# Key heads split and moved in layer 1's first stage, and eight downs put behind the last projections

### What is the reference?

```python
h = modulate(rmsnorm(x, norm1[l]), shift, scale)       # 2048 latent and 256 context tokens
z = h @ w_in[l]
k = rmsnorm(z_k.reshape(b, n, 2, 64), k_gain)          # key heads, latent ones then turned:
k = k * cos + rotate_half(k) * sin                     # 2-D rotary
v = z_v
xfour = jnp.fft.fft2(z_f, axes=(1, 3), norm="ortho").real
...
u = dwconv3(h @ w_up, conv_w)                          # conv_ffn, D_FF = 2816
a, bval = u[..., :D_FF], u[..., D_FF:]
x = x + gate * ((silu(a) * bval) @ w_down)
```

### What does the change do?

In layer 1's first stage, TensorE issues the key head of tile `ti - 3` after the last downs of tile `ti`. ScalarE does the key square and the values ahead of the shifts, the Fourier copies behind them, and the key's root one step later. VectorE's key head is split into the multiplication (`k_scaled`) and the turn (`k_turn`), with the turn ahead of the next scaling. The rotary table for tile 3 is loaded behind the first eleven Fourier tables. In both layers, the last 8 downs of the last-but-one group (tile 4) and their adds move behind the last up projections and the last hidden block.

```diff
@@ downs_of @@
+        if g == len(GROUPS) - 1:
+            where["rest"] = todo[-8:]
+            todo = todo[:-8]
@@ TensorE @@
-                head("k", l, 0, ti)            # was the end of kvf(l, ti)
...
+                    if l and ti > 2:
+                        head("k", l, 0, ti - 3)
                     if ti:
                         sums(l, 0, ti - 1)
                     if l and ti > 1:
...
+                if l:
+                    head("k", l, 0, 2)
                 sums(l, 0, 4)
                 for ti in range(3 if l else 0, 5):
                     kvf(l, ti)
+                    head("k", l, 0, ti)
...
+                for d in where["rest"]:
+                    down(l, *d)
@@ ScalarE @@
                     squares(l, 0, ti)
+                    if l and ti > 2:
+                        k_rstd(l, ti - 3)
                     if ti:
                         norm_rstd(l, 0, ti - 1)
-                        if l:
-                            shift1(l, ti - 1)
                     if l and ti > 1:
-                        kvf(l, ti - 2)
+                        k_square(l, ti - 2)
+                        v_out(l, ti - 2)
+                    if l and ti:
+                        shift1(l, ti - 1)
+                    if l and ti > 1:
+                        f_out(l, ti - 2)
+                if l:
+                    k_rstd(l, 2)
                 norm_rstd(l, 0, 4)
                 if l:
+                    k_square(l, 3)
+                    v_out(l, 3)
                     shift1(l, 4)
-                    kvf(l, 3)
-                    kvf(l, 4)
+                    f_out(l, 3)
+                    k_rstd(l, 3)
...
+                k_square(l, 4)
+                v_out(l, 4)
+                f_out(l, 4)
+                k_rstd(l, 4)
@@ VectorE @@
                         last_adds(l - 1, ti)
+                        if ti > 2:
+                            k_turn(l, ti - 3)
                         if ti:
                             scale1(l, ti - 1, 0)
+                        if ti > 1:
+                            k_scaled(l, ti - 2)
...
                 if l:
+                    k_turn(l, 2)
                     scale1(l, 4, 0)
-                    k_head(l, 3)
-                k_head(l, 4)
+                    k_scaled(l, 3)
+                    k_turn(l, 3)
+                k_scaled(l, 4)
+                k_turn(l, 4)
...
+                for d in where["rest"]:
+                    add_down(l, *d)
                 if l < DEPTH - 1:
                     vectors(l + 1)
@@ SyncE @@
-                for ti in (1, 2, 3):
+                for ti in (1, 2) if l else (1, 2, 3):
                     krope(l, ti)
...
                 for st in steps[:11]:
                     dft(l, *st)
+                if l:
+                    krope(l, 3)
                 krope(l, 4)
```

More of the change, by code:

```diff
@@ L1168, in evac, with k_square, v_out @@
                 e.activation(out=out, in_=in_, func=AF.Identity, **kw).then_inc(*up(evac_done, name, frees=[pname]))
-            def kvf(l, ti):
+            def k_square(l, ti):
                 head("k", l, 0, ti, ("kp", l, ti))
+            def v_out(l, ti):
                 t0, nt = C0[ti] // 128, CW[ti] // 128
@@ L1177, in kvf, with f_out @@
                     *up(evac_done, ("V", l, ti), frees=[("vp", l, ti)]))
+            def f_out(l, ti):
                 if ti in full_tiles(l):
@@ L1185, in kvf, with k_rstd @@
                             evac(big[:, 6 + half, c:c + 512], src[:, ::-1], ("fp", l, half, ti), ("fx", l, half, ti))
+            def k_rstd(l, ti):
                 h = ("k", l, 0, ti)
@@ L1216, in scalar_program @@
                         if ti:
-                            kvf(l, ti - 1)
-                    kvf(l, 4)
+                            k_square(l, ti - 1)
+                            v_out(l, ti - 1)
+                            f_out(l, ti - 1)
+                            k_rstd(l, ti - 1)
+                k_square(l, 4)
+                v_out(l, 4)
+                f_out(l, 4)
+                k_rstd(l, 4)
                 act.wait_ge(at("hT", l, 0, 4, 7))
@@ L1385, in scale1, with head_scaled @@
                         *up(norm_done, n, frees=[rn] if k == 7 else []))
-            def head(what, l, j, ti, pname, dst, dname):
+            def head_scaled(what, l, j, ti, pname):
                 h = (what, l, j, ti)
@@ L1394, in head, with head_turn @@
                     *up(head_done, ("y", h), frees=[pname]))
+            def head_turn(what, l, j, ti, dst, dname):
+                h = (what, l, j, ti)
+                W = CW[ti]
+                y = tb_at(("y", h), W)
                 dve.wait_ge(at("y", h), free(*tfp.prior[("t1", h)]))
@@ L1437, in last_adds, with k_scaled, k_turn @@
                     add_down(l, len(GROUPS) - 1, ti, dch)
-            def k_head(l, ti):
+            def k_scaled(l, ti):
                 if l == 0 and ti:
                     mod_block(0, late_mods(ti)[0])
-                head("k", l, 0, ti, ("kp", l, ti), KTt[:, cols(ti)], ("kT", l, 0, ti))
+                head_scaled("k", l, 0, ti, ("kp", l, ti))
+            def k_turn(l, ti):
+                head_turn("k", l, 0, ti, KTt[:, cols(ti)], ("kT", l, 0, ti))
             for blk in range(8):
@@ L1453, in vector_program @@
                         last_adds(l - 1, ti)
+                        if ti > 2:
+                            k_turn(l, ti - 3)
                         if ti:
                             scale1(l, ti - 1, 0)
+                        if ti > 1:
+                            k_scaled(l, ti - 2)
                     else:
                         scale1(l, ti, 0)
-                    if ti > (1 if l else 0):
-                        k_head(l, ti - (2 if l else 1))
-                        if l == 0:
+                        if ti:
+                            k_scaled(l, ti - 1)
+                            k_turn(l, ti - 1)
                             mod_block(0, late_mods(ti - 1)[-1])
                 if l:
+                    k_turn(l, 2)
                     scale1(l, 4, 0)
-                    k_head(l, 3)
-                k_head(l, 4)
+                    k_scaled(l, 3)
+                    k_turn(l, 3)
+                k_scaled(l, 4)
+                k_turn(l, 4)
                 if l == 0:
```

### What does the profiler show before the change?

The page is one execution under the profiler, slowest core; times in us unless marked ns, Lnnn a source line. Parts: engine busy times, 40 slices in busy tenths (PEclk is TensorE's granted clock), DMA queues, the critical chain, the costliest instruction groups (busy, mean ns, idle before and its releaser), DMA issues.

```text
span 2898.2 us, 44255 instructions; the slowest of 8 cores (2889.3 to 2898.2 us)
## 1 busy us (share of the span) xinstructions
PE 2687.4 (93%) x14156; PEld 1219.0 (42%) x14156; DVE 1829.7 (63%) x2473; ACT 1457.5 (50%) x2128; POOL 469.8 (16%) x507
## 2 busy tenths in 40 slices
PE   3798999899999899999987989999999989999996
PEld 3554333245445344555443442222444434444443
DVE  0524556555545688888896245555444569888897
ACT  5726999822224653333238369998222275333325
POOL 0101111133343200000000001111434320000000
PEclk8899999999999999999999999999999999999998
DMA  9652332021211220222101300001122122112202
GB/s 216 122 107 50 63 55 42 15 46 27 46 20 28 44 44 16 44 44 37 30 9 48 71 9 4 4 5 34 33 40 46 27 37 49 26 29 44 44 15 117
DMA packets 44158, 129.86 MB, mean 45 GB/s; under 512 B 4384, under 2 KB 5536, under 8 KB 43936
## 3 DMA queue, kind: packets, MB, share of 16 engines
q0 software_dynamic: 31264, 94.52, 19.0%
q1 hardware_dynamic: 12672, 32.50, 3.4%
HBM read 213.12 MB, written 8.39 MB: 76 GB/s over the span
## 4 chain that ended last, share of the span: by engine, by line
PE 79%; DVE 7%; ACT 6%; issue 3%; DMA 3%; POOL 1%; DVEq 0%; ACTq 0%; SPq 0%; POOLq 0%
PE ps L744 78%; ACT mreg L1265 2%; DMA big<-x 2%; DVE rs L1554 1%; ACT hT L1156 1%; ACT hT L1135 1%; DVE big L1603 1%; DVE tb L1514 1%; ACT hT L1282 0%; PE ps L832 0%; DVE tf L1547 0%; ACT L1139 0%; PE ps L1109 0%; DMA mreg<-dftl 0%; DMA ring<-wmod 0%
## 5 line engine op out<-in xcount | busy, mean ns | idle before, releaser
L744 PE MATMUL ps<-hT,ring 128*128 128x512 bf16 (+1 forms) x6416 | 1417.8, 369 | 25.4 <-ACT hT L1282 8.9
L744 PEld LDWEIGHTS ps<-hT,ring 128*128 128x128 bf16 x6416 | 627.3, 98 | 716.5 <-issue 46.4
L1265 ACT ACTIVATE mreg<-ps 128x1024 bf16<-128x1024 f32 (+1 forms) x584 | 552.5, 1034 | 41.6 <-PE ps L744 38.0
L1275 ACT ACTIVATE tb<-ps 128x512 bf16<-128x512 f32 (+1 forms) x288 | 164.4, 572 | 486.1 <-PE ps L744 469.6
L1168 ACT ACTIVATE pbuf<-ps 128x512 bf16<-128x512 f32 (+1 forms) x396 | 218.1, 569 | 351.7 <-PE ps L744 266.5
L744 PE MATMUL ps<-mreg,VA 128*128 128x512 bf16 (+1 forms) x1168 | 355.1, 386 | 8.4 <-DVE tf L1547 8.0
L1431 DVE SCALAR_TENSOR_TENSOR latT<-ps,vecs,latT 128x512 f32<-128x512 f32 x384 | 281.3, 745 | 83.9 <-PE ps L744 83.5
L1593 DVE TENSOR_TENSOR tf<-ps,tb 128x512 f32<-128x512 f32 (+1 forms) x216 | 142.7, 661 | 279.9 <-ACT tb L1275 113.3
L744 PE MATMUL ps<-big,KTt 64*128 64x512 bf16 (+1 forms) x1168 | 229.4, 387 | 36.8 <-ACT mreg L1265 28.9
L744 PE MATMUL ps<-big,mreg 128*128 128x512 bf16 (+1 forms) x864 | 230.1, 375 | 23.6 <-DVE big L1667 23.1
L1771 POOL TENSOR_TENSOR rs<-rs,tf 128x512 f32<-128x512 f32 (+1 forms) x144 | 173.7, 1206 | 387.6 <-DVE tf L1593 386.6
(11 more groups left out here) (121 smaller groups left out, 2605.1 us busy)
## 6 DMA issues: line engine op xcount, KB each, us to landing
ring<-wmod POOLq DMA_DIRECT2D x48, 512.0 KB, 6.6
ring<-win POOLq DMA_DIRECT2D x48, 512.0 KB, 7.1
ring<-wup POOLq DMA_DIRECT2D x44, 512.0 KB, 5.3
big<-x SPq DMA_DIRECT2D x4, 2048.0 KB, 19.5
out<-hT SPq DMA_DIRECT2D x4, 2048.0 KB, 7.9
big<-dftl SPq DMA_DIRECT2D x24, 256.0 KB, 9.5
mreg<-wdn POOLq DMA_DIRECT2D x24, 256.0 KB, 6.5
cbt<-wbr POOLq DMA_DIRECT2D x16, 320.0 KB, 8.3
```

The source lines that it names most:

```text
L744: ins = e.matmul(out, a, b, start=start and i == 0, stop=stop and i == n - 1)
L1265: e.activation(out=mh2_at(n)[:, :, 0:W], in_=ps[:, b0:b0 + 2, 0:W], func=AF.Exp, scale=0.125).then_inc(*up(exp_done, n, frees=[("s", l, pi ...
L1275: e.activation(out=tb_at(n, CW[ti]), in_=bank("g", l, c, ti, i)[:, 0:CW[ti]], func=AF.Sigmoid).then_inc(*up(gate_done, n, frees=[("g", l, ...
```

### How long did it take before?

| | us |
|---|---|
| median of 3 runs | 2896.38 (2895.98 to 2899.85) |
| the profiled execution's own time | 2899.86 |
| its span, slowest core (core 2) | 2898.2 |
| spans of all cores | 2889.3 to 2898.2 |
| TensorE busy | 2687.4 (93%) |
| VectorE busy | 1829.7 (63%) |
| ScalarE busy | 1457.5 (50%) |
| GpSimd busy | 469.8 (16%) |

### Did it help?

Run time went down by 0.68%.

The changed kernel took 2880.57 us (median of four runs, 2876.94 to 2883.55) against 2897.53 us before; the ratio is 0.9932, 95% interval 0.9905 to 0.9959. By the two medians it is 17.0 us faster, by the ratio 19.7 us (0.7%); the interval holds both. Executions in which the cores of a die ran at a lower granted clock are left out of all ratios and of the medians of the experiments. In the profiled executions the median span of the eight cores fell from 2893.2 to 2875.6 us.

The account below looks back on a forecast made before the run. The prediction held that where the change acts no engine is full and an order of work sets the time. It took 2896.4 - 7.5 (stage) - 3.5 (downs of both layers) = about 2885.5 us, range 2880 to 2893.

Parts of the forecast that it names:

- The slower rival: Each turn holds scaling up longer than the wait it fills, eight late adds paid twice: about 2903 us, chance 0.04.
- The downs in layer 1: End of layer 1: eight downs and adds bring the last hidden tile about 5.3 us earlier, 2 us net.
- The downs in layer 0: End of layer 0: eight downs and adds bring the last hidden tile about 5.3 us earlier, 1.5 us net.
- The stage, 7.5 us forecast: Layer 1's first stage: reordering saves 7.5 us before the folding matmuls, in terms of 1, 1.5, 3.5 and 1.5 us.
- About 1 us before tile 3's adds, from the earlier square: Layer 1's first stage: ScalarE's earlier square of the keys saves about 1 us before tile 3's adds.
- 1.5 us because those adds are no longer paced by a slow TensorE: Tile 3's adds: TensorE does the downs before the key head at full clock instead of half, saving 1.5 us.
- 3.5 us net where tile 1's head stood: From scaling's end to the next adds: 5.9 us less 0.75 for the multiplication and about 1.5 for the turn's excess.
- 1.5 us at the tail, where key squares no longer queue behind shifts: Tail of layer 1's first stage: key squares no longer wait behind shifts, saving 1.5 us.

### Why the prediction missed its range

**The main cause of the measured gain** is that VectorE's queue in layer 1's first stage no longer holds the whole key head between a tile's scaling and the next tile's adds. The stage, from the scaling of tile 0 to the last work ahead of the folding matmuls, fell from 80.0 to 69.45 us. With the reorder of the stage alone, the downs in their old places, it was 67.8 us and the kernel about 12 us faster. With only VectorE's turn moved behind the scaling it was 78.8 us, nearly the old value, though TensorE and ScalarE kept their new order. With only ScalarE's shifts put back ahead of the key square it was 75.7 us. The second part is the downs: alone they made the kernel 7 us faster. About 1.7 us of the stage's gain is not shown to be the order's: at the tail TensorE ran at half clock on six of eight cores before, on none in the changed kernel, and two cores of the kernel before did without it as well.

**That the time falls, and by most of its mechanisms, was right.** A serial order of work set this stage, and the turn fits into the wait for the root. But 11 us were forecast, and 17.0 us (the medians) to 19.7 us (the ratio) were measured. The ratio on the 2896.4 us from which the forecast started gives 2876.7 us, below its range of 2880 to 2893; the median of 2880.57 us lies at the range's lower edge. By the landmarks of the profiled cores the gain is 10.5 us in the stage, 1.7 by the downs of layer 0 and 5.9 by those of layer 1. The largest miss is the last of the three, and after it the stage's first and last terms. The slower rival, about 2903 us if each turn held scaling up and the late adds were paid twice, had no working beside it; from the adds, the scalings of tiles 2 and 3 came 0.2 us sooner and 1.3 us later than before, and the late adds cost 3.4 and 0.45 us.

**The downs in layer 1, 2 us forecast, 5.9 measured. This step failed:** "But VectorE does these adds first thing afterwards, with all banks held, so 5.3 us come back less the part in which it used to wait for a TensorE at half clock." That makes 3.3 us that come back, and 0.45 us came back (62.91 to 63.36 us from the last hidden block to the end); with the downs alone it was 1.0 us, and this stretch is certain to about 1 us only. Rows of the chain itself say 0.5 us: from the start of the last hidden block to the first sum of squares it was 13.8 us before and 14.3 with the late adds. The part that was taken off was named rightly and far too small. Before, TensorE came out of a wait of 11.25 us at a granted clock of 0.53 for 5.7 us, and VectorE stood behind it. With the late adds the wait is 6.15 us and the half clock 2.9 us, and VectorE's 24 adds, 15.9 us in a row, just keep level with TensorE's 16 downs, which stand ahead of the sum of squares. The lead itself was 6.4 us rather than 5.3; why it is more here than in layer 0 stays open.

**The downs in layer 0, 1.5 us forecast, 1.7 measured:** the hidden block came 5.2 us earlier, and 3.4 us came back because VectorE does the late adds and then the adds of tiles 0 and 1, one behind the other, ahead of the first scaling. This step held.

**The stage, 7.5 us forecast, 10.5 measured, 8.8 at an equal clock.** Its four terms:
- *About 1 us before tile 3's adds, from the earlier square:* 2.8 us. The square's place was sized about right: put back behind the shifts, it cost 1.35 us here. What the term left out is that these adds also stood behind the rest of tile 0's head on VectorE. They began 1.9 us after the head's multiplication (1543.55 to 1545.41), and now 0.4 us after it (1541.25 to 1541.65).
- *1.5 us because those adds are no longer paced by a slow TensorE:* they do run in 5.35 us without a gap, but only 0.2 us reached the next scaling (8.64 to 8.41). ScalarE now makes the key's root ahead of the norm's, and VectorE waits for both. This term was not won.
- *3.5 us net where tile 1's head stood:* 4.0. The stretch behind the scaling shrank by 5.3 (11.27 to 5.97), of which 1.5 is the earlier square. The next stretch, with the turn in it, grew by 1.3 (7.54 to 8.84), for which 1.5 was forecast because the turn would outlast the wait. The size held, partly by luck: with the turn moved out of it this stretch still took 8.85 us, and VectorE waited 3.49 us for ScalarE, which makes two roots there instead of one.
- *1.5 us at the tail, where key squares no longer queue behind shifts:* 3.5. Between the scalings of tiles 3 and 4 it is 1.5 us, and with the shifts put back first 1.4 of it was lost again: that is the term as forecast. Behind the last scaling it is 2.0 us, of which 1.66 is the clock: eight matmuls took 3.15 us at a granted clock of 0.61 on one core before and 1.89 us at 1.00 on another, with 20.2 and 18.56 us for the stretch. With the downs alone, and the stage in its old order, all eight cores took 18.56 us. So only 0.35 us are left for the order, unless the new order is what kept the clock up, which no run shows. As far as the forecast goes, that part was luck.

All this rests on queues in which a later instruction does not pass an earlier one. The rows show it: with the shifts put back ahead of the key square, VectorE waited 1.41 us for the square, and the adds of tile 4, which do not use it, waited behind. The Trainium skill, "PSUM — Partial Sum Buffer" (Engine vs sequencer instructions), says that the queues of ScalarE, VectorE and GpSimd are strictly first in, first out. The trace agrees.

What stays open: TensorE's own order (downs ahead of the key head) was not undone alone. With VectorE's head split as it is, the head would hold a bank until the turn, the turn stands behind the adds, and the adds need eight downs with a bank each, the head's among them; by this argument such a kernel would never end, and it was not tried. The later load of tile 3's rotary table was not undone alone either; on the changed kernel's slowest core neither TensorE nor VectorE waits for a transfer in this stage.

### What carries over to other kernels?

In a stage where every engine is partly idle, write down one engine's queue for one tile and mark the waits that it cannot avoid. Work with a detour over other engines belongs into those waits, and only the short piece that others wait for belongs behind the long instructions. Before charging moved work to an engine, ask whether that engine sets the pace where the work lands: the same eight adds cost 3.4 us at one border and 0.45 us (1.0 us when moved alone) at the other.

### What did the runs show of the hardware?

The same matmuls on the critical path ran at either level of the clock, from kernel to kernel and from core to core. Eight matmuls of 512 columns took 3.36 us at a granted clock of 0.55 (most of it 1.2 GHz) behind a wait of 2.71 us, and 1.89 us at 1.00 (2.4 GHz) behind one of 2.44 us in the kernel that has the reordered stage but the downs in their old places. On another core of the changed kernel they were fast too (timeline of core 2):

```profile
1563.82 0.38 PE L747 MATMUL ps<-tb,cbt 128*128 128x512 bf16 x1 [1.85 <-DVE tb L1423]
1564.03 1.89 PE L747 MATMUL ps<-hT,cbt 128*128 128x512 bf16 x8
```

So cores of one execution differ by 1.3 us in this stage (68.1 and 68.2 us on two cores, 69.4 to 69.5 on six, from the first scaling to the pad column). Before, they differed by 1.7 us (78.3 on two, 79.9 to 80.0 on six), there by the clock at tile 4's projections. The Trainium skill, "TensorE: Matmul & The Clock Gate" (Wait — 56ns, not 53.3ns?), gives 426.7 ns from start to start at 512 columns while the array is at its lower clock and 215.7 ns at the higher. The trace agrees: eight in 1.89 us, less the 0.38 us that a single one takes, are seven starts of 216 ns; eight in 3.62 us, in the kernel with the turn behind the scaling, less 0.58 us for a single one, are seven of 434 ns. A stretch of a few matmuls behind a wait of 2 to 3 us is therefore priced with either clock, and a difference of 1.5 us between two versions there need not be the merit of either.
